# Layer norm statistics by four small products with tokens in partitions, in a two-layer hybrid decoder step

## The edit

The sum of squares goes to 88 partitions instead of being repeated in all: four products have 88 tokens each as their stationary operand and one column of ones as the moving one, which gives 88 x 4 sums. ScalarE takes the root and VectorE the reciprocal of those 88 x 4 values. Four further products, the new piece "spread", multiply a column of them, repeated 128 times as the stationary operand, with an 88 x 88 identity, which leaves 128 x 352 values in PSUM; the scaling reads them there. For the first two chunks the spread comes after step 6 on TensorE and both scaling halves come before step 7's addition on VectorE (the first half came before step 6's). For the third chunk of the first layer the spread comes after the slot (30, 1).

```diff
             pe_norm(pe, l, NCH - 1, "square")
             if l == 0:
-                pe_tiles(pe, [(30, 1), (31, 0), (31, 1), (30, 2), (31, 2)])
-        NORM_PE = {1: ("sum",), 5: ("square",)}
-        NORM_DVE = {2: ("centre0", "centre1"), 4: ("sum",), 6: ("root", "scale0"), 7: ("scale1",), 8: ("low0",),
+                pe_tiles(pe, [(30, 1)])
+            pe_norm(pe, l, NCH - 1, "spread")
+            if l == 0:
+                pe_tiles(pe, [(31, 0), (31, 1), (30, 2), (31, 2)])
+        NORM_PE = {1: ("sum",), 5: ("square",), 6: ("spread",)}
+        NORM_DVE = {2: ("centre0", "centre1"), 4: ("sum",), 6: ("root",), 7: ("scale0", "scale1"), 8: ("low0",),
                     9: ("low1",)}
...
+            elif what == "square":
+                if n:
+                    pe.wait_ge(ln_n, 2 * n)
+                if n == NCH:
+                    pe.wait_ge(ln_t, sums_before(NCH))
+                pe.wait_ge(ln_t, sums_before(n) + 1)
+                for q in range(TOKQ):
+                    mm = pe.matmul(ps[0:CQ, 7, q:q + 1], ln_sum[:, c % 2, q * CQ:q * CQ + CQ], ones[:, 0:1],
+                                   start=True, stop=True)
+                mm.then_inc(ln_v, 1)
             else:
-                if n:
-                    pe.wait_ge(ln_r, n)
-                pe.wait_ge(ln_t, sums_before(n) + 1)
-                pe.matmul(bank(7, n=CH), ones[:, :], ln_sum[:, c % 2, :], start=True, stop=True).then_inc(ln_v, 1)
+                pe.wait_ge(ln_w, n + 1)
+                for q in range(TOKQ):
+                    mm = pe.matmul(ps[:, 7, P + q * CQ:P + q * CQ + CQ], rstd[0:CQ, q:q + 1].to_broadcast([CQ, P]),
+                                   ident[0:CQ, 0:CQ], start=True, stop=True)
+                mm.then_inc(ln_v, 1)
+        TOKQ, CQ = 4, CH // 4
+        rstd = stat[:, 56:60]
...
-                root = ln_sq[:, 0, :]
+                root = ps[:, 7, P:P + CH]
...
                 elif what == "root":
                     dve.wait_ge(ln_r, n + 1)
-                    v.then(dve.reciprocal(root, root))
+                    dve.reciprocal(rstd[0:CQ, :], rstd[0:CQ, :]).then_inc(ln_w, 1)
...
                 elif what.startswith("scale"):
                     dve.wait_ge(ln_c, 2 * n + 2)
+                    dve.wait_ge(ln_v, 2 * n + 2)
                     dve.tensor_tensor(r, r, wide(root), ALU.mult).then_inc(ln_n, 1)
...
                 elif what == "root":
-                    act.wait_ge(ln_v, n + 1)
-                    act.activation(ln_sq[:, 0, :], bank(7, n=CH), ACT.Sqrt, scale=1.0 / D,
-                                   bias=eps[:, 0:1]).then_inc(ln_r, 1)
+                    act.wait_ge(ln_v, 2 * n + 1)
+                    act.activation(rstd[0:CQ, :], ps[0:CQ, 7, 0:TOKQ], ACT.Sqrt, scale=1.0 / D,
+                                   bias=eps[0:CQ, 0:1]).then_inc(ln_r, 1)
```

More of the change, by code:

```diff
@@ L436, in build @@
         mxs_ready = sem("mxs_ready")
-        ln_a, ln_s, ln_c, ln_q, ln_t, ln_v, ln_r, ln_n, ln_y = (sem("ln_" + n) for n in "ascqtvrny")
+        ln_a, ln_s, ln_c, ln_q, ln_t, ln_v, ln_r, ln_n, ln_y, ln_w = (sem("ln_" + n) for n in "ascqtvrnyw")
         z_out = sem("z_out")
```

## The computation

```python
def layer_norm(x, g, b):
    xf = x.astype(jnp.float32)
    mu = jnp.mean(xf, axis=-1, keepdims=True)
    var = jnp.mean(jnp.square(xf - mu), axis=-1, keepdims=True)
    y = (xf - mu) * lax.rsqrt(var + NORM_EPS) * g.astype(jnp.float32) + b.astype(jnp.float32)
    return y.astype(x.dtype)
...
    for l in range(DEPTH):
...
        xp = layer_norm(DEEPNORM_ALPHA * xp + yp, ln_g[l], ln_b[l])
        xs = layer_norm(DEEPNORM_ALPHA * xs + ys, ln_g[l], ln_b[l])
```

## Baseline

| | |
|---|---|
| time, median of 3 | 1457.9 us (1457.19 to 1460.32) |
| the profiled execution | 1459.37 us, its span 1457.8 us |
| TensorE busy | 1401.9 us, 96% of the span |
| VectorE busy | 800.2 us, 55% |
| ScalarE busy | 578.4 us, 40% |
| chain that ended last | TensorE 89%, VectorE 5%, ScalarE 2%, issue 2%, DMA 1% |
| granted TensorE clock, 688 to 708 us (first layer's output projection) | 1.00 |
| the same, 770 to 786 us (after the first layer's last sum of squares) | 0.80 |
| the same, 1443.9 to 1446.2 us (after the second layer's last sum of squares) | 0.50 |

### Its profile

The page is one execution under the profiler, slowest core; times in us unless marked ns, Lnnn a source line. Parts: engine busy times, 40 slices in busy tenths (PEclk is TensorE's granted clock), DMA queues, the critical chain, the costliest instruction groups (busy, mean ns, idle before and its releaser), DMA issues.

```text
span 1457.8 us, 23946 instructions
## 1 busy us (share of the span) xinstructions
PE 1401.9 (96%) x9592; PEld 1246.3 (85%) x9592; DVE 800.2 (55%) x1480; ACT 578.4 (40%) x1035; POOL 112.2 (8%) x211
## 2 busy tenths in 40 slices
PE   6999999999999998999998999999999999999994
PEld 6988999777676666579997798999999989999993
DVE  4386643155655665655885154424444548636677
ACT  3068421136555565442552133304444115312343
POOL 1000000000000405700002000000100001000000
PEclk9999999999999999999999999999999999999997
DMA  6101132230000226755565220122443221114562
GB/s 215 46 30 44 32 115 81 67 123 9 6 1 1 73 59 196 230 173 162 175 204 200 76 87 30 59 59 58 65 66 80 75 88 44 46 42 157 165 216 93
DMA packets 59488, 136.60 MB, mean 94 GB/s; under 512 B 8985, under 2 KB 37882, under 8 KB 58610
## 3 DMA queue, kind: packets, MB, share of 16 engines
q1 hardware_dynamic: 49298, 113.68, 24.1%
q0 software_dynamic: 10080, 21.39, 6.4%
HBM read 121.53 MB, written 13.50 MB: 93 GB/s over the span
## 4 chain that ended last, share of the span: by engine, by line
PE 89%; DVE 5%; ACT 2%; issue 2%; DMA 1%; SPq 0%; ACTq 0%; DVEq 0%
PE ps L547 16%; PE ps L549 15%; PE ps L548 15%; PE ps L601 5%; PE ps L602 5%; PE ps L603 5%; PE ps L934 4%; PE ps L946 2%; PE ps L975 2%; PE ps L1105 2%; PE ps L2884 1%; PE ps L1610 1%; PE ps L1668 1%; PE ps L2893 1%; PE ps L1636 1%
## 5 line engine op out<-in xcount | busy, mean ns | idle before, releaser
L547 PE MATMUL ps<-x_hi,w_hi 128*128 128x352 f32 x1416 | 471.9, 333 | 14.4 <-DVE w_lo L495 11.4
L549 PE MATMUL ps<-x_hi,w_lo 128*128 128x352 f32 x1416 | 459.1, 324 | 0.0
L548 PE MATMUL ps<-x_lo,w_hi 128*128 128x352 f32 x1416 | 458.6, 324 | 0.0
L547 PEld LDWEIGHTS ps<-x_hi,w_hi 128*128 128x128 f32 x1416 | 269.7, 190 | 28.4 <-issue 16.1
L548 PEld LDWEIGHTS ps<-x_lo,w_hi 128*128 128x128 f32 x1416 | 270.4, 191 | 1.4 <-issue 1.0
L549 PEld LDWEIGHTS ps<-x_hi,w_lo 128*128 128x128 f32 x1416 | 269.2, 190 | 0.0
L489 ACT ACTIVATE w_hi<-w_raw 128x1024 fp32r<-128x1024 f32 (+1 forms) x107 | 123.3, 1152 | 287.4 <-PE ps L549 188.3
L495 DVE TENSOR_TENSOR w_lo<-w_raw,w_hi 128x1024 fp32r<-128x1024 f32 (+1 forms) x107 | 143.5, 1342 | 56.6 <-ACT w_hi L489 56.0
L601 PE MATMUL ps<-mx_hi,w_hi 128*128 128x352 f32 x480 | 157.5, 328 | 0.3 <-issue 0.2
L602 PE MATMUL ps<-mx_lo,w_hi 128*128 128x352 f32 x480 | 153.8, 320 | 0.0
L603 PE MATMUL ps<-mx_hi,w_lo 128*128 128x352 f32 x480 | 153.8, 320 | 0.0
(11 more groups left out here) (452 smaller groups left out, 1803.6 us busy)
## 6 DMA issues: line engine op xcount, KB each, us to landing
w_raw<-in_w_out SPq DMA_DIRECT2D x48, 640.0 KB, 3.9
w_raw<-in_w_in SPq DMA_DIRECT2D x59, 512.0 KB, 3.6
page<-in_cache_mla SPq DMA_DIRECT2D x128, 128.0 KB, 2.5
kvs<-in_mem_cache SPq DMA_DIRECT2D x16, 512.0 KB, 5.7
x_res<-in_xT SPq DMA_DIRECT2D x24, 176.0 KB, 2.4
x<-x_next POOLq DMA_DIRECT2D x3, 1408.0 KB, 8.2
x_res<-x SPq DMA_DIRECT2D x24, 176.0 KB, 2.3
w_mem<-in_w_mem SPq DMA_DIRECT2D x2, 2048.0 KB, 10.1
```

The source lines that it names most:

```text
L547: pe.matmul(out, w_hi[:, u % 2, kk], x_hi[:, k, chunk(c)], start=(k == 0), stop=False)
L548: pe.matmul(out, w_hi[:, u % 2, kk], x_lo[:, k, chunk(c)], start=False, stop=False)
L549: mm = pe.matmul(out, w_lo[:, u % 2, kk], x_hi[:, k, chunk(c)], start=False, stop=(k == KX - 1))
```

## A guess before measuring

TensorE, busy for 96% of the span, was taken to bound the kernel except at the second layer's end, where the norm's chain does; 4.3 + 1.4 + 0.5 - 0.7 = 5.5 us more gave 1463.4 us, range 1459.0 to 1467.0.

## Measured

About level: a run takes 0.32% more time than it did.

The changed kernel took 1463.07 us (median of 8 runs, 1461.68 to 1464.17), the kernel before 1457.92 us (8 runs, 1456.54 to 1460.32). The ratio is 1.0032, with a 95% interval of 1.0022 to 1.0041: about 5 us slower. The profiled execution took 1461.68 us, its span 1460.1 us.

The account below looks back on a forecast made before the run.

Parts of the forecast that it names:

- The bound: Through both output projections, additions to TensorE's queue lengthen the kernel and VectorE and ScalarE savings are worth nothing; TensorE busy 96%.
- The four norms inside the projections: Inside the projections, sixteen small products replace the old pair's 0.33 us: 1.1 us a norm, 4.3 us for four.
- The price of a small product: On TensorE, each new small instruction was taken at 0.09 us, as for four of 128 columns, mostly loading weights.
- The end of the first layer: There TensorE queues slots behind the squares at a lower clock; the spread adds about 1.4 us.
- the allowance of 0.5 us: The first scaling half comes a step later, pushing the affine pieces and weight splits behind it: 0.5 us allowed.
- The end of the second layer: The norm runs alone, so its chain sets the time; from product to scaling 4.5 us becomes 3.8, 0.7 saved.
- The strongest way to the other side: Small products cost half, four norms add 1.0 us, first layer's end nothing, the tail gives back 2.4: 1456.5 us.

## Afterwards

### Why the forecast was right, and where its terms were off

The forecast was 1463.4 us, measured were 1463.07, against 1457.92 before. The cause: TensorE sets the time (96% busy), and the change gives it more to do, in order, while most of what it takes away lay on engines that TensorE did not wait for. Each norm's two instructions for the squares became eight, and eight more spread the result: 1.55 us of TensorE's stream in place of 0.59. The reciprocal's 2.35 us shrank to 0.17 us of VectorE, but inside the projections VectorE had worked most of that off beside TensorE's own products. With the new norm only in the four places inside the projections the kernel took 1460.31 us, 2.4 more than before; with the old norm put back only at the end of the first layer it took 1459.86 us, 3.2 less than the changed kernel.

- *The bound.* The forecast said that inside the projections whatever enters TensorE's queue lengthens the kernel, and that what VectorE and ScalarE save there is worth nothing. The first half held: each of these norms took 0.96 us more of TensorE's stream. The second half did not. In the kernel before, TensorE was held for 0.40 us (second layer) and 0.42 us (first layer) in the first chunk's norm, by a weight split that stood on VectorE behind the reciprocal, and it waited 2.37 us for the first layer's last sum. In the changed kernel the two holds are gone and the last wait is 1.17 us: about 2 us back.
- *The four norms inside the projections, forecast 4.3 us.* Too much: the trace gives 0.64, -0.16, 0.73 and 0.98, in all 2.2 us. The term that failed is the saving on VectorE that was put at nothing, the 2 us just named. A second one was mis-sized: the product taken away was put at 0.33 us, read to the start of the next product, but that product was slowed too; read to the second one, the old pair held the stream for 0.59 us. The new instructions were priced a little low (1.44 us a norm, against 0.66 for the squares and 0.89 for the spread), so the price came to 0.96 us a norm instead of 1.1.
- *The price of a small product.* At full clock the trace has the eight instructions of the squares in 0.58 us, 0.072 each, and those of the spread in 0.81 us, 0.101 each; at half clock the spread took 1.72 us, 0.215 each. The Trainium skill, "TensorE: Matmul & The Clock Gate", section "LDWEIGHTS (loading the stationary operand)", says that loading weights takes as long as it has columns, columns / 1.2 in ns, whatever the number of rows. An estimate by it is 73 ns for 88 columns and 107 for 128. The spacing in the trace agrees at full clock; the load records themselves are longer there, 0.158 and 0.190 us, and overlap.
- *The end of the first layer, forecast 1.4 us for the spread and 0.5 for a scaling that moves a step later.* Too little by the trace: the product of squares came 0.88 us later behind the sum, and from there to the seventh slot of the next projection it took 2.93 us longer. The step that failed was to count the spread as time in the queue alone. The norm now visits TensorE twice, and the second visit stood behind a slot of 24 products: VectorE waited 7.0 us for it, scaling began 4.3 us later than before although the reciprocal was done 2.7 us sooner, and TensorE itself then waited 1.68 us for the low parts. The 0.88 us is the scaling that moved a step later, as the allowance of 0.5 us meant: ScalarE's affine work and weight split of chunk 1 came later, and VectorE's sum of squares of chunk 2 behind them.
- *But the place alone is not the cause.* With the spread straight behind the squares the wait for low parts was gone and this stretch was 1.4 us shorter, yet the kernel took 1463.26 us, no less: TensorE then stood 0.56 us for root and reciprocal and did the spread at half clock, 1.72 us, with slots waiting. The old norm had no second visit, so the slots ran while ScalarE and VectorE took root and reciprocal. With the new norm at this end alone the two places took 1460.29 and 1459.76 us, which their intervals do not tell apart. In both pairs the earlier place ran at a slightly lower average clock (0.9868 against 0.9879, 0.9873 against 0.9882); whether that took the 1.4 us is not shown.
- *How much that end is worth is settled only in part.* Taken back it gave 3.2 us; added alone to the kernel before it cost 1.2 us (ratio 1.0000 to 1.0018). The traces give 3.4 and 2.1.
- *The end of the second layer, forecast 0.7 us saved.* It was 0.54 us. Here nothing else runs, and the chain from squares to scaling is all that counts: 4.52 us became 3.98. The shorter root and reciprocal gave 2.5 us, and the spread at half clock, 2.0 us, took most of it.
- *The strongest way to the other side,* small products at half the price and 2.4 us back at the end, did not come: they cost about what four instructions of 128 columns in the trace before had shown (0.09 us each), and the end gave back 0.54.

The total came out within 0.4 us by luck, because two errors cancelled: 2.1 us too much for the four norms inside, 1.9 too little for the end of the first layer.

### What to carry to other kernels

A shorter operation on an engine in the shadow of the busy one is worth its time only where that engine is waited for: here 12 us less VectorE work saved 1.2 us at one sum, 0.4 us at each of two weight splits and about 0.5 us at the very end. So look for the waits of the busy engine before putting such a saving at nothing. Moving data between layouts by small products cost TensorE eight weight loads here each time, and a second in-order visit; ask what stands in its queue ahead of that visit, and what it could have done meanwhile. To price a short instruction in a stream, read the start of the second instruction behind it, not the first.

### What the runs showed of the hardware

Two executions differ also in stretches where the code is the same, and the clock that TensorE was granted differs there. Window of the kernel before (stretch, length, busy of PE, PEld, DVE, ACT and POOL with instructions, granted clock, DMA share, GB/s):

```profile
0.00:40.00 40.00, 27.36 (x136) 27.11 (x137) 15.88 (x16) 13.90 (x11) 5.39 (x13) 0.91 0.58 196
```

The same window of the changed kernel:

```profile
0.00:40.00 40.00, 27.49 (x145) 27.20 (x146) 15.79 (x16) 13.90 (x11) 5.39 (x13) 0.96 0.59 196
```

The changed kernel's execution was 1.35 us ahead when the first norm began, with the same code up to there and TensorE's waits the same to 0.1 us. Between the seventh slot and the second layer's first norm another 1.76 us went the same way, 1.57 of them around one fall of the clock: in the kernel before the granted clock was 0.66 on average from 1185 to 1190 us, in the changed one 1.00. Differences of 1 to 2 us between two such traces are thus read by stretches, never from the spans.
